# A stream of weights in transfers of 64 partitions instead of 128

### Which function is being tuned?

```python
def layer(x, pool_buf, conv_buf, offset, ...):
    h = rmsnorm(x, norm_g)
    proj = jnp.einsum('btd,dc->btc', h, w_in)                  # D_MODEL 2048 -> 10240 columns
    xa, za, v, bg, cg, zb, ga, gb = jnp.split(proj, SPLIT_IDX, axis=-1)
    ya, new_pool = pool_mixer(xa, pool_buf, offset, w_pool_mix, pool_scale)
    ya = ya * jax.nn.silu(za)
    yc, new_conv = conv_mixer(cg * v, conv_buf, w_conv)
    yb = bg * yc * jax.nn.silu(zb)
    merged = (jax.nn.sigmoid(ga + b_gate[:D_MODEL]) * jnp.einsum('bte,ed->btd', ya, w_proj_pool)
              + jax.nn.sigmoid(gb + b_gate[D_MODEL:]) * jnp.einsum('bte,ed->btd', yb, w_proj_conv))
    x = x + jnp.einsum('btd,de->bte', merged, w_out)
    return x, new_pool, new_conv
```

### What does the change do?

Each unit is loaded by two transfers, one for partitions 0 to 63 and one for partitions 64 to 127, each with a semaphore of its own. A first half waits for the second half of the unit three in front, a second half for the first half of the unit two in front: each transfer waits for the half five in front. So five halves, about 2.5 MB, are in flight. Whoever uses a unit waits for both halves. The first two units too come in two transfers each, with no wait. The last two units keep their halves by columns, and take over the same waits, one for each half.

```diff
-        first_landed = [sem(f"first_landed{w}") for w in FIRST_UNITS]
-        raw_landed = [sem(f"raw_landed{k}") for k in range(R_RAW + 7)]
+        first_landed = [[sem(f"first_landed{w}_{h}") for h in range(2)] for w in FIRST_UNITS]
+        raw_landed = [[sem(f"raw_landed{k}_{h}") for h in range(2)] for k in range(R_RAW + 7)]
...
-        def landed_in_front(w):
+        def landed_in_front(w, units):
             cols, u = 0, w - 1
-            while cols < 2 * UNIT_COLS:
+            while cols < units * UNIT_COLS:
                 cols, u = cols + UNITS[u][1], u - 1
             return u
...
+        ROWS = slice(0, P // 2), slice(P // 2, P)
...
+            def wait_in_front(w, h):
+                u, part = (landed_in_front(w, 2), 1) if h == 0 else (landed_in_front(w, 1), 0)
+                if u in LAND_HALVED:
+                    sp.wait_ge(half_landed[u][part], 16)
+                elif u in FIRST_UNITS:
+                    sp.wait_ge(first_landed[u][part], 16)
+                elif u > 0:
+                    sp.wait_ge(raw_landed[SLOT[u]][part], raw_count(u))
...
             for w in FIRST_UNITS:
-                sp.dma_start(raw(w, 0, UNIT_COLS), UNITS[w][0]).then_inc(first_landed[w], 16)
+                for h, rows in enumerate(ROWS):
+                    sp.dma_start(raw(w, 0, UNIT_COLS)[rows, :], UNITS[w][0][rows, :]).then_inc(first_landed[w][h], 16)
             for w in range(len(FIRST_UNITS), NU):
...
                 if BEFORE[w] is not None:
                     sp.wait_ge(*place_free(BEFORE[w]))
-                u = landed_in_front(w)
-                if u in FIRST_UNITS:
-                    sp.wait_ge(first_landed[u], 16)
-                elif u in LAND_HALVED:
-                    sp.wait_ge(half_landed[u][1], 16)
-                elif u > 0:
-                    sp.wait_ge(raw_landed[SLOT[u]], raw_count(u))
...
                 if w in LAND_HALVED:
                     for h, (k0, k1) in enumerate(HALVES):
+                        wait_in_front(w, h)
                         sp.dma_start(raw(w, k0 * P, k1 * P), source[:, k0 * P:k1 * P]) \
                             .then_inc(half_landed[w][h], 16)
                     continue
-                sp.dma_start(raw(w, 0, cols), source).then_inc(raw_landed[SLOT[w]], 16)
+                for h, rows in enumerate(ROWS):
+                    wait_in_front(w, h)
+                    sp.dma_start(raw(w, 0, cols)[rows, :], source[rows, :]).then_inc(raw_landed[SLOT[w]][h], 16)
...
-                act.wait_ge(raw_landed[SLOT[w]], raw_count(w))
+                for half_of_rows in raw_landed[SLOT[w]]:
+                    act.wait_ge(half_of_rows, raw_count(w))
```

More of the change, by code:

```diff
@@ L457, in first_by_raw @@
                 for w in UNITS_OF[s]:
-                    pe.wait_ge(first_landed[w], 16)
+                    for h in range(2):
+                        pe.wait_ge(first_landed[w][h], 16)
                     for c, (k0, n) in enumerate(X_CHUNKS):
@@ L470, in x_by_raw @@
                 for c, w in enumerate(UNITS_OF[s]):
-                    pe.wait_ge(raw_landed[SLOT[w]], raw_count(w))
+                    for half_of_rows in raw_landed[SLOT[w]]:
+                        pe.wait_ge(half_of_rows, raw_count(w))
                     for k in range(KD):
```

### What does the profiler show before the change?

One profiled execution on the slowest core, in us unless ns is written; L12 is line 12 of the kernel. 1 busy time (PEld: TensorE's weight loads), 2 busy tenths in 40 slices (PEclk: granted clock), 3 DMA queues, 4 the chain that ended last, 5 costly groups with the idle time before them and its releaser, 6 DMA issues.

```text
span 381.0 us, 8637 instructions; the slowest of 8 cores (378.2 to 381.0 us)
## 1 busy us (share of the span) xinstructions
PE 358.7 (94%) x3648; PEld 349.3 (92%) x3648; DVE 320.7 (84%) x322; ACT 280.8 (74%) x355; POOL 4.4 (1%) x9
## 2 busy tenths in 40 slices
PE   2899999999999999999899999999999999999992
PEld 2799999999999988998799999999999998899992
DVE  2357889898988897997998989698898898899994
ACT  3287669866987588759978697677787768888762
POOL 3000000000000000000000000000000000000000
PEclk9999999999999999999999999999999999999998
DMA  7999999999999999999999999999999999999933
GB/s 206 319 326 343 323 335 333 342 333 335 335 338 331 342 324 323 327 340 344 340 332 336 336 338 333 304 339 342 339 334 335 348 331 330 323 356 340 306 116 119
DMA packets 18471, 121.71 MB, mean 319 GB/s; under 512 B 2304, under 2 KB 2688, under 8 KB 4352
## 3 DMA queue, kind: packets, MB, share of 16 engines
q1 hardware_dynamic: 18432, 121.15, 95.2%
HBM read 119.89 MB, written 1.25 MB: 318 GB/s over the span
## 4 chain that ended last, share of the span: by engine, by line
DMA 69%; PE 16%; DVE 5%; ACT 5%; issue 3%; SPq 1%; DVEq 0%; ACTq 0%
DMA raw<-w_in_dram 40%; DMA raw<-w_proj_dram 12%; PE ps L426 10%; DMA in_m<-w_in_dram 8%; PE ps L431 5%; DMA xg<-w_in_dram 5%; DVE lo L847 3%; ACT hi L665 3%; DMA raw<-w_out_dram 2%; DMA in_m<-w_proj_dram 2%; DVE xg L1128 1%; ACT L822 0%; ACT window L744 0%; ACT hi L657 0%; DVE za L857 0%
## 5 line engine op out<-in xcount | busy, mean ns | idle before, releaser
L847 DVE TENSOR_TENSOR lo<-raw,hi 128x2048 bf16<-128x2048 f32 x74 | 169.1, 2289 | 27.2 <-ACT hi L665 21.7
L426 PE MATMUL ps<-x_op,hi 128*128 128x272 f32 (+2 forms) x1216 | 166.4, 293 | 4.2 <-ACT hi L665 4.0
L426 PEld LDWEIGHTS ps<-x_op,hi 128*128 128x128 f32 x1216 | 156.9, 188 | 6.3 <-ACT hi L665 5.1
L665 ACT ACTIVATE hi<-raw 128x2048 fp32r<-128x2048 f32 x63 | 120.5, 1912 | 30.3 <-DMA raw<-w_in_dram 27.0
L431 PE MATMUL ps<-x_bf,lo 128*128 128x136 bf16 (+2 forms) x1216 | 79.9, 224 | 0.2 <-DVE lo L847 0.2
L431 PEld LDWEIGHTS ps<-x_bf,lo 128*128 128x128 bf16 x1216 | 72.8, 98 | 3.0 <-DVE lo L847 0.4
L426 PE MATMUL ps<-m_op,hi 128*128 128x272 f32 x256 | 35.2, 292 | 0.0
L657 ACT ACTIVATE hi<-raw 128x1024 fp32r<-128x1024 f32 x30 | 30.0, 1049 | 5.4 <-DMA raw<-w_in_dram 2.6
L426 PEld LDWEIGHTS ps<-m_op,hi 128*128 128x128 f32 x256 | 32.8, 188 | 0.3 <-DVE m_op L869 0.2
L847 DVE TENSOR_TENSOR lo<-xg,hi 128x2048 bf16<-128x2048 f32 x12 | 27.5, 2289 | 6.1 <-ACT hi L665 6.1
L847 DVE TENSOR_TENSOR lo<-in_m,hi 128x2048 bf16<-128x2048 f32 x12 | 27.5, 2289 | 5.3 <-ACT hi L665 5.3
(11 more groups left out here) (118 smaller groups left out, 257.7 us busy)
## 6 DMA issues: line engine op xcount, KB each, us to landing
raw<-w_in_dram SPq DMA_DIRECT2D x58, 1024.0 KB, 9.5
raw<-w_proj_dram SPq DMA_DIRECT2D x14, 1024.0 KB, 9.3
in_m<-w_in_dram SPq DMA_DIRECT2D x11, 1024.0 KB, 9.3
xg<-w_in_dram SPq DMA_DIRECT2D x11, 1024.0 KB, 9.2
raw<-w_out_dram SPq DMA_DIRECT2D x10, 1024.0 KB, 9.1
in_x<-w_out_dram SPq DMA_DIRECT2D x2, 1024.0 KB, 9.2
in_y<-w_out_dram SPq DMA_DIRECT2D x2, 1024.0 KB, 9.5
in_x<-w_out_dram SPq DMA_DIRECT2D x4, 512.0 KB, 9.7
```

Source lines behind the costliest of these rows:

```text
L426: return nc.tensor.matmul(out[:, 0:2 * w].rearrange("p (h n) -> p h n", h=2), hi[:, PART[n] % R_HI, k * P:(k + 1) * P], op, start=first, s ...
L665: nc.scalar.activation(hi[:, n % R_HI, 0:cols], raw(w, 0, cols), ACT.Copy).then_inc(hi_made, 1)
L847: nc.vector.tensor_tensor(lo[:, n % R_LO, 0:cols], raw(w, 0, cols), f32(hi[:, n % R_HI, 0:cols]), ALU.subtract).then_inc(lo_made, 1)
```

### What were the times without the change?

| | before |
|---|---|
| median of 3 runs | 383.4 us |
| the profiled execution, its own time | 382.93 us |
| its span on the slowest core (core 6) | 381.0 us |
| spans of the 8 cores | 378.2 to 381.0 us |
| granted TensorE clock, mean of a core | 0.994 to 0.997 |
| busy: TensorE, weight loads, VectorE, ScalarE | 358.7, 349.3, 320.7, 280.8 us |
| read from HBM by one core | 119.89 MB |

### Did it help?

The kernel after the change takes 527.7 us (median of 4 runs, 523.32 to 530.01) against 383.2 us before in the same comparison: a ratio of 1.378, with a 95% interval of 1.371 to 1.384. The profiled execution of after has a span of 526.6 us on its slowest core.

What follows compares the result with a forecast made beforehand. The prediction took the weight stream to bound the kernel, with TensorE only just behind. It added about 8 us (2% to 3% of some 310 us of stream) to 383.4 us, giving 391 us, with a range of 377 to 460 us.

Steps and rivals of the forecast that it cites:

- the weight stream bounds the kernel, with almost no slack: From 240 to 320 us: DMA engines busy 1.00 at 331 and 337 GB/s, TensorE 39.4 us of each 40.
- SyncE has room for twice the issues, and nothing starts earlier: At the weight loads: SyncE waits 2.7 us for most landings; a unit is used only when both halves have landed.
- twice the transfers and 2.5 MB in flight cost 2% to 3%, 8 us: Over some 310 us of stream: about a hundred more transfers and less in flight add about 8 us.
- the 391 us: Whole kernel: the forecast time, 383.4 us before plus 8 us.
- their loss of 4%: Last 512 KB transfers of the kernel before: 320 against 334 GB/s, taken as an upper estimate for halved transfers.
- the effect of the 64 partitions: Weight stream: 16 engines can't write 64 partitions at full rate; losing a fifth adds some 77 us; chance 0.3.
- the upper bound of 460 us: Whole kernel: slow end of the range, the time if 64 partitions cost a fifth of the rate.
- the prediction's 310 us of stream: Stretch of weight streaming, some 310 us, to which the prediction applied its losses of rate.
- this 600 us: Weight stream alone: about 600 us by the Trainium skill's 196 against 328 GB/s, 64 partitions reaching 8 of 16 ports.

### Why was the prediction wrong?

The main cause: the transfers to 64 neighbouring partitions. The DMA engines stay busy for all of the time, but each packet of 8 KB takes 572 ns in the median instead of 309 ns, and the stream falls from 334 GB/s in the middle of the kernel before to 238 GB/s on the slowest core. The 119.89 MB at 334 GB/s are 359 us, at 238 GB/s 504 us: 145 us more, and the kernel took 527.7 instead of 383.2 us, 144.5 us more. With every other partition in a half instead of 64 neighbours, and the rest of the change kept, the kernel took 393.1 us, where the kernel before took 392.4 us on the same chip (one run each).

- **That the weight stream bounds the kernel, with almost no slack: right.** Before, the DMA engines were busy for 1.00 of the middle of the kernel and TensorE for 39.4 of 40 us. So the loss of rate passed into the time nearly in full: the rate in the middle fell from 334 to 238 GB/s, a factor of 1.40, and the time rose by a factor of 1.378.
- **That SyncE has room for twice the issues, and nothing starts earlier: right.** SyncE still waits about 1.6 us for most landings, and less than 0.1 us lies between two links of the chain of waits.
- **That twice the transfers and 2.5 MB in flight cost 2% to 3%, 8 us: near what could be measured, on weak grounds.** This was the term that made the 391 us. With the same doubling and depth, but halves by columns on all 128 partitions, the slowest cores took 1.0003 of before (0.9992 to 1.0014); but their clock was 0.92 and TensorE busy for 40.00 of 40 us, so that a per cent or two of the stream could hide. On cores at a clock of 0.993 to 0.997 the halves by columns took 385.2 us in the median and the kernel before, on the same chip, 377.5 us: 7.7 us, or 5.5 us beside cores of before on another chip. (The packets there are of 4 KB, and a part may be theirs.) That it comes so near is in part luck: the term was read from the last transfers of the kernel before, 512 KB each at 320 GB/s, where the stream is fading anyway, and half of their loss of 4% is 2%, not 2% to 3%. In any case it is nothing of the size of the outcome. Nor would more depth have helped: with eight halves in flight the changed kernel took 527.4 us.
- **That the effect of the 64 partitions is a rival with a chance of 0.3 and a loss of a fifth at most: this is the step that failed.** The prediction treated a halved transfer like the halved ones of the trace, although those lie on all 128 partitions. No row of before had one on 64, the price was not read but guessed, and the sum held nothing for it. The loss of rate is (334 - 238) / 334 = 29%, not 20%, so the upper bound of 460 us was too low. With the loss as measured, the prediction's 310 us of stream become 310 x 334 / 238 = 435 us, which gives 383 + 125 = 508 us. The rest is the 310 us, also too short: on the page of before the rate is over 300 GB/s in 37 slices of 9.5 us, some 350 us, and these become 491 us, which gives 383 + 141 = 524 us.

The stream to 64 neighbouring partitions had 238 to 254 GB/s on the eight cores, beside 334 GB/s before: on the slowest core 0.71. The Trainium skill (SBUF — State Buffer, "Door 1: The DMA port swizzle") states 196 GB/s for 1 MiB on partitions 0 to 63 against 328 GB/s on 128, a factor of 0.60. This case agrees in the direction; the loss here is smaller. By the Trainium skill's factor the stream would have taken about 600 us, an estimate; measured are 527.7 us, and the measurement decides. The prediction itself gave this 600 us, and its range ended at 460 us. The Trainium skill (SBUF — State Buffer, "Can I just issue two DMAs to hit both halves?") says that two transfers in flight on the two sides of the array serialize, with +6% over one. In this case too transfers to both sides in flight together, five or eight of them, did not bring the rate of 128 partitions back.

With half of the bytes moved to partitions 32 to 95, and the rest in quarters to 0 to 31 and 96 to 127, the kernel took 518.3 us and only one packet in twenty took less than 455 ns. The Trainium skill (SBUF — State Buffer, "Door 1: The DMA port swizzle") counts the ports that a range of partitions reaches, and by that count alone partitions 32 to 95 reach all 16 and would be fast; here they were not. So either something beside the count matters, such as which engine is given which rows, or the quarters in flight beside the middle half slowed it. This stays open, and so does why 64 neighbours are slow at all: packets of 1.85 times the duration would fit two engines in turn on one path, but which engine writes which rows is not in the trace. An attempt to hold eight engines back by one half took 548.5 us, against 519.25 and 533.57 us with the same extra bytes spread over all engines; as the trace does not show that the engines were parted in that way, it decides nothing about which of them share a path. Also open is why the rate wanders on one core (216 to 276 GB/s in slices of 13 us) and why the cores, 378 to 381 us before, now end between 490 and 527 us.

TensorE's granted clock, 0.94 in the mean after and 0.996 before, is no cause: its longest waits are for ScalarE, which waits for landings, and on a chip where the kernel before had a clock of 0.92 it took 393.3 us. The clock fell in a kernel in which TensorE is idle for a quarter of the time.

### What carries over to other kernels?

In a kernel bound by its stream, a split by partitions is not a split in size: halve a transfer by columns, or by every other partition, and keep each transfer spread over all 128 partitions. Even that was not free: with twice the transfers by columns, cores at the full clock took 5.5 to 7.7 us longer. When the DMA engines are busy all the time but the rate has fallen, look at the time of one packet: it tells slower packets from a lack of transfers. Here the packets were slower, and eight halves in flight instead of five did not cure it (527.4 us). And when no row of a trace has the kind of transfer that a change brings, its price is unknown, and the range has to hold what is known of it from elsewhere, here the 600 us.

### What did the runs show of the hardware?

- Most packets of 8 KB take about 309 ns on one DMA engine (26.5 GB/s) in the kernel before, about two in three, and packets of 4 KB 159 ns (25.8 GB/s) in the run with halves by columns.
- Slower packets do not show in the share of busy time: 8 KB packets of 572 ns in the median go with a DMA share of 1.02, those of 309 ns with 1.00.
- 64 partitions in steps of two had 335 and 338 GB/s with TensorE as the limit; 64 neighbours had 238 GB/s on the slowest core, with the stream as the limit.
- Five transfers of 512 KB in flight, by columns or by every other partition, had 324 to 338 GB/s; three of 1 MB had 331 and 337 GB/s. At the full clock the former, by columns, took 5.5 to 7.7 us longer.
